# TensorE multiplies a constant block into an unread PSUM bank in five waits of a two-block transformer kernel

## What was changed

A helper multiplies the identity by 512 columns of the constant tile, in float32, into a bank that nothing reads. It sets no semaphore and waits for none. It is called at five points of TensorE's program, with 9, 8, 16, 8 and 5 multiplies.

```diff
+    def keep_pace(n, b):
+
+        for _ in range(n):
+            mm(bank(b), ident, KC[:, 0:512], True, True)
...
         staggered(16, scores, None, None, turn, values)
+        keep_pace(9, 0)
...
             with nc.Else():
                 pass
 
+            keep_pace(8, 0)
             pool.wait_ge(*consumed(end1 - 1))
...
                 last.then_inc(gate_spread.sem, 1)
+            keep_pace(16, 5)
 
         def combine_scalar():
...
         last.then_inc(gate_spread.sem, 1)
+        keep_pace(8, 4)
 
     def mix_scalar():
...
             last.then_inc(row_turned.sem, 1)
+        keep_pace(5, 6)
         pe.wait_ge(*af_made(0))
         for c in xc:
             last = pe.transpose(bank(5)[0:16, c * P:(c + 1) * P], af[:, c * 16:c * 16 + 16], ident)
```

## The program it belongs to

```python
def reference(x, c, ctx, ...):
    x = first_block(x, c, ctx, ...)         # layer 0: hgrn2 + differential attention, then wo, then routed_moe
                                            # layer 1: windowed attention, then routed_moe, then rms_norm
    return second_block(x, c_2, ctx_2, ...) # token_mixer (conv, SSD, Fourier, gates, w_out), then expert_choice_ffn

def expert_choice_ffn(h, w_router, w_e_gate, w_e_up, w_e_down):
    aff = jax.nn.softmax((h @ w_router).astype(jnp.float32), axis=-1)
    top_aff, top_idx = lax.top_k(jnp.swapaxes(aff, 1, 2), cap)
    xe = jax.vmap(lambda hb, ib: hb[ib])(h, top_idx)
    hid = silu(einsum(xe, w_e_gate)) * einsum(xe, w_e_up)
    ye = einsum(hid, w_e_down) * top_aff[..., None]
    return ...                              # scatter-add of ye by token
```

## Where the time went without the edit

| what | value |
|---|---|
| time, median of 3 runs | 2796.32 us (2795.35 to 2801.36) |
| the profiled execution, its own time | 2797.12 us |
| span of its profile | 2795.7 us |
| TensorE busy | 2388.2 us, 85% of the span |
| mean granted TensorE clock | 0.947 of full speed |
| chain that ended last, by engine | PE 62%, DMA 20%, DVE 10%, ACT 3% |

### Profiler output for the unedited kernel

How to read it: one execution, slowest core, us unless ns; L and a number is a source line. 1 busy time by engine, 2 the same in 40 slices (tenths; PEclk the granted TensorE clock), 3 DMA queues, 4 the chain that set the end, 5 groups by cost and what they waited for, 6 DMA issues and landing times.

```text
span 2795.7 us, 31565 instructions
## 1 busy us (share of the span) xinstructions
PE 2388.2 (85%) x12939; PEld 1475.5 (53%) x12939; DVE 1267.3 (45%) x2018; ACT 980.7 (35%) x1556; POOL 114.6 (4%) x171
## 2 busy tenths in 40 slices
PE   5977777589999999598899999879989969877776
PEld 3745655468888888463434343338677753211111
DVE  2478447579999999436311010025575451000001
ACT  3345323278888888314200000035444341000000
POOL 1010300100000000200000000000002000000000
PEclk8989899789999999699899999989999989999999
DMA  9279920289999998648499999973103558999997
GB/s 352 85 282 327 361 76 17 89 312 389 393 394 393 392 390 315 220 167 301 178 389 409 409 409 409 409 276 117 60 20 138 188 214 347 409 409 409 409 409 300
DMA packets 242411, 809.06 MB, mean 289 GB/s; under 512 B 10225, under 2 KB 10375, under 8 KB 241998
## 3 DMA queue, kind: packets, MB, share of 16 engines
q1 hardware_dynamic: 226688, 753.88, 69.9%
q0 software_dynamic: 12000, 37.16, 3.8%
q10 hardware_dynamic: 3568, 15.88, 1.4%
HBM read 775.28 MB, written 31.60 MB: 289 GB/s over the span
## 4 chain that ended last, share of the span: by engine, by line
PE 62%; DMA 20%; DVE 10%; ACT 3%; issue 2%; SPq 1%; DVEq 0%; POOL 0%; PEldq 0%; ACTq 0%; POOLq 0%
PE PS L256 60%; DMA ring<-in_w_e_down 6%; DMA ring<-in_moe_w_up 4%; DMA ring<-in_w_e_up 4%; DMA ring<-in_w_e_gate 3%; PE PS L2222 1%; DVE hgrn L1023 1%; SPq L394 1%; DMA ring<-in_moe_w_down 1%; DMA ring<-in_ada_w 1%; DVE hgrn L1013 1%; PE PS L570 1%; DVE SM L2858 0%; DVE SM L1491 0%; DVE cut L430 0%
## 5 line engine op out<-in xcount | busy, mean ns | idle before, releaser
L430 DVE TENSOR_TENSOR cut<-ring,cut 128x1024 fp32r<-128x1024 f32 x492 | 584.5, 1222 | 241.4 <-ACT cut L422 230.0
L422 ACT CAST cut<-ring 128x1024 fp32r<-128x1024 f32 x492 | 509.1, 1054 | 335.8 <-PE PS L256 306.9
L256 PE MATMUL PS<-cut,xeT 128*128 128x512 f32 x1536 | 364.7, 394 | 3.3 <-DVE cut L430 3.2
L256 PEld LDWEIGHTS PS<-cut,xeT 128*128 128x128 f32 x1536 | 285.8, 189 | 67.8 <-DVE cut L430 6.3
L256 PE MATMUL PS<-ring,XE 128*32 128x512 f32 x1008 | 224.1, 594 | 60.2 <-DMA ring<-in_w_e_up 35.8
L256 PE MATMUL PS<-ring,hidT 128*64 128x512 f32 (+1 forms) x1024 | 230.6, 599 | 45.4 <-DMA ring<-in_w_e_down 32.6
L256 PE MATMUL PS<-ring,xeT 128*64 128x512 f32 x1024 | 231.8, 603 | 14.7 <-DMA ring<-in_moe_w_gate 8.6
L256 PE MATMUL PS<-cut,parts 128*128 128x512 f32 x864 | 208.9, 403 | 27.9 <-DVE cut L430 18.2
L256 PE MATMUL PS<-parts,cut 128*128 128x512 f32 x864 | 204.7, 397 | 3.6 <-DVE cut L430 3.6
L256 PEld LDWEIGHTS PS<-cut,parts 128*128 128x128 f32 x864 | 166.9, 194 | 68.9 <-issue 16.5
L4057 DVE TENSOR_TENSOR X<-X,PS 128x512 f32<-128x512 f32 x8 | 5.1, 684 | 414.1 <-PE PS L256 414.1
(11 more groups left out here) (581 smaller groups left out, 2610.1 us busy)
## 6 DMA issues: line engine op xcount, KB each, us to landing
ring<-in_moe_w_gate SPq DMA_DIRECT2D x64, 2048.0 KB, 12.1
ring<-in_moe_w_up SPq DMA_DIRECT2D x64, 2048.0 KB, 12.1
ring<-in_moe_w_down SPq DMA_DIRECT2D x64, 2048.0 KB, 12.1
ring<-in_w_e_up SPq DMA_DIRECT2D x32, 2048.0 KB, 23.8
ring<-in_w_e_down SPq DMA_DIRECT2D x32, 2048.0 KB, 24.0
ring<-in_w_e_gate SPq DMA_DIRECT2D x31, 2048.0 KB, 23.8
ring<-in_ada_w SPq DMA_DIRECT2D x24, 2048.0 KB, 12.2
ring<-in_w_in SPq DMA_DIRECT2D x13, 2048.0 KB, 7.8
```

The lines of the kernel that those rows point to most:

```text
L256: return pe.matmul(o, l, r, start=start, stop=stop, **kw)
L422: act.copy(self.bufs[i % len(self.bufs)][0], w).then_inc(self.high.sem, 1)
L430: dve.tensor_tensor(low, w, high.bitcast(F32), ALU.subtract).then_inc(self.low.sem, 1)
```

## A guess before measuring

Short VectorE and ScalarE chains were taken to bound the kernel where the change acts, with TensorE waiting. 3.6 + 3.2 - 2.2 = 4.6 us gave 2800.9 us, range 2795.5 to 2804.5.

## Timing with the edit

The kernel needs nearly the same time, 0.33% more.

| | before | after |
|---|---|---|
| time, median | 2799.06 us (2795.35 to 2806.39, 9 runs) | 2808.66 us (2804.53 to 2812.39, 9 runs) |
| ratio after to before | | 1.0033, 95% interval 1.0021 to 1.0045 |
| span of the profiled execution | 2795.7 us | 2803.7 us |
| mean granted clock | 0.947 | 0.953 |

0.0033 of 2799 us is 9.2 us, with an interval of 5.9 to 12.6. The forecast was 4.6 us. TensorE was busy for 87% of the span instead of 85%, its mean clock rose, and the kernel became slower.

A forecast was written before the change was run, and what follows sets the result against it.

The forecast's parts named there:

- the choice of tokens: Between row transposes and the affinities' turn: five fillers take 4.3 us, so turn, serial choice and weight stream come 3.6 us late.
- eight fillers last to about 1868.3: After layer 1's experts, TensorE ending at 1861.43: the meeting waits for its drain, so VectorE begins 3.2 us late.
- the meeting's own turn-round: Meeting after layer 1's experts: estimated step from the fillers' end, about 1868.3, to VectorE's start near 1869.1.
- The 2.2 us that the clock was to give back: Ahead of wo, in layer 1's norm and the second norm: work at 0.50 clock speeds up, 0.6, 0.6 and 1.0 us back.
- the three places whose fillers end inside their wait: Ahead of wo, layer 1's norm and the second norm: fillers fit their waits; 0.6, 0.6 and 1.0 us expected back.
- The sixteen fillers never leave half clock: Ahead of layer 1's norm: they last 27 us, overrun their meeting by some 10 us, nothing is given back; 2813 us.

## Review

### Why the prediction was wrong

The forecast was 2800.9 us, 4.6 us slower; 9.2 us (5.9 to 12.6) were measured. The direction was right. Of the two losses that the forecast added up, 3.6 us at the choice of tokens and 3.2 us at the end of layer 1's experts, the second was mis-sized, and it is the main cause of the measured loss: VectorE's start there came 10.4 us later, and with the eight fillers of this place alone the kernel took 6.7 us longer (3.9 to 9.5).

**The step that failed: "eight fillers last to about 1868.3", 3.2 us late.** It took the fillers at the end of layer 1's experts to begin with the end of TensorE's last sums and to run at full clock, and it added 0.8 us for the meeting's own turn-round. The wait that it had wrong is TensorE's own. Behind the sums TensorE jumps past the blocks of late tokens, which these inputs don't use, and the branch held its sequencer for 6.48 us in the kernel after, 4.5 us of them behind the sums. So the first filler began 4.57 us after the sums; by then the clock had fallen, the first half of the group ran at half clock, and it took 10.18 us instead of 6.9. VectorE left the meeting 10.4 us later than before instead of 3.2: 4.6 us for the late start and 3.3 for the longer group, nearly all of it the clock (7.13 us were measured for the same eight at full clock), less 0.7 because the meeting itself takes next to no time. With all the other fillers and without these eight the kernel was 2.5 us slower (-0.6 to 5.6).

That it is the jump was shown by moving the fillers. Put ahead of the branch, the same eight follow the sums without a pause, take 7.13 us and delay VectorE by 2.7 us in place of 10.1, and the branch lasts its 6.17 us beside them. With two fillers behind the branch the pause was 4.33 us and VectorE was 3.3 us late, though two would have fitted before ScalarE was done. The row of before had the hint: VectorE's idle time there ended with TensorE's queue, not with ScalarE, although TensorE had issued no work for over four microseconds.

Why the branch takes so long is argued, not shown. The trace has an instruction transfer in just this pause; the DMA view of the kernel after, for 1856 to 1861 us (queue, kind: packets, MB, share), shows it:

```profile
q8 instruction: 1, 0.02, 1.4%
```

In all eight traces such a packet, of 16 KB, starts 1.7 to 2.5 us after the sums, but the trace does not say for which engine. The Trainium skill says in "Runtime: NRT & Kernel Launch", section "Instruction fetch mechanics", that a taken branch to a target outside of the window of loaded code has to fetch it by DMA before execution goes on; this trace agrees, with one such packet in the pause of 4.57 us.

**The choice of tokens, 3.6 us, fits.** Five fillers between the row transposes and the affinities' turn took 4.46 us and the trace shows the turn 3.4 us late. By time, the other four places together were 2.5 us slower and three of them 0.8 us faster, which leaves 3.3 us for this one, uncertain by some 4 us.

**The 2.2 us that the clock was to give back are neither shown nor ruled out.** With only the three places whose fillers end inside their wait, the time changed by -0.8 us (-3.9 to 2.2). In one execution the transposes of layer 1's norm ran at full clock, 3.68 us instead of 5.60, in another with the same fillers they took 5.35. Behind the second block's mixer nothing came back in the trace after: its transposes took 3.65 us as before, and the router's multiplies behind them waited for the router weights in any case (1.79 us, against 1.20 before).

**"The sixteen fillers never leave half clock"**, the way to 2813 us, did not happen: the clock rose on the way and they took 15.9 us, inside their wait.

**What stays open.** At the meeting the traces show VectorE 10.1 us late with the eight fillers alone and 24.1 with twenty-four; the medians show 6.7 (3.9 to 9.5) and 20.7 (17.1 to 24.3). No stage that gives back the difference was found. A pair of traces can't settle it: from this meeting to the end of the second block's mixer, where no filler stands, the seven other traces differ from the one before by -1.4 to +2.9 us.

### What to carry to other kernels

Fill an idle engine only after finding out why it idles: a pause that ends with "issue" and no releaser can be a branch that holds the engine's sequencer, here for over 6 us. Work put behind the branch starts after it, while work put ahead of it runs during it. A filler in front of a meeting or of a wait is on the path as soon as it outlasts the slowest partner, so count from the earliest end of the wait; here five fillers in a gap of 0.7 us made the next step 3.4 us late. A full clock can be worth something only if it outlasts the last gap and if TensorE, not a transfer or the engines that empty its banks, ends the next stage; in the three places that fit, the time changed by -0.8 us (-3.9 to 2.2).

### What the runs showed of the hardware that was not expected

A jump past unused code cost TensorE 4.3 to 5.1 us, from the last sums to the next instruction behind the jump, in the seven traces in which nothing stands between them. In all eight traces the branch's record is 6.2 to 7.0 us long on TensorE. It held up the meeting already before the change: ScalarE was done 3.69 us after the sums, TensorE's drain 4.40 us after them. In that trace an earlier meeting would have gained next to nothing, though, because the chain that ended last ran there through the load of the final norm's gain, which landed at 1867.22:

```profile
1858.96 8.26 DMA final_g<-in_final_norm_g
```

The clock was not the same from one execution to the next at the same point of the same program. After fillers that ended 3.39 us ahead of wo's transposes, four transposes took 0.66 us in the kernel after and 1.12 us in the run with three places. Ahead of the first filler (444 us in the kernel after) the programs do the same work, and yet at the same transposes, some 413 us into the span, the other seven traces stood between 5.0 us ahead of the one before and 0.3 us behind it. A gain of one or two microseconds from the clock is smaller than this scatter.
